# Gate and input tiles of a linear recurrence as seven block products a pair, one norm pass between two models, and gate tiles last

### What does this kernel compute?

```python
# first model, its end
    h = h + gt2[:, None, :] * moe
    return rmsnorm(h, normf_g)

# second model: 16 learned tokens are put ahead (528 columns); each layer is norm, mixer, norm, feed-forward
def griffin_swa_mixer(u, w_in, ...):
    gate, xr, q, k, v = split(u @ w_in)
    xr = causal_dwconv(xr, conv_w, conv_b)
    y_a = gelu(gate) * rg_lru(xr, w_a, b_a, w_x, b_x, lam)   # linear recurrence, 8 blocks of 128
    y_b = swa_sink_alibi(q, k, v, sinks)
    return concatenate([y_a, y_b]) @ w_out

def mamba2_mixer(u, w_in, ...):
    z, xbc, dt = split(u @ w_in)          # z: gate, 2048 wide; xbc: 4096 wide
    xbc = silu(causal_dwconv(xbc, conv_w, conv_b))
    y = ssd_chunked(...)                  # 5 chunks of 104 or 106 tokens here, 8 groups of 4 heads,
                                          # a state carried from chunk to chunk
    y = (y + d_skip * xs) * silu(z)
    yg = y by groups; yg = yg * rsqrt(mean(yg * yg) + EPS)
    return (yg * gate_norm) @ w_out
```

### What does the change do?

Between the models, the norm that ends the first (over 512 columns) and the one that begins the second (over 528) were taken one after the other. Now one pass of squares feeds both: the sum of squares weighted by the squared gain, gathered by TensorE while h is still being updated, gives the combined root by a logarithm and an exponential; the plain sum, added up by GpSimd, gives the root for h itself, and h is scaled after the second model's first convolution. The 16 learned tokens are normed apart, ahead. (`gain_in` is the product of the two gains, `gain_sq` the squared first gain plus 1e-6, `eps2` 1e-12.) Six matmuls that nothing reads stand before. In in0, pairs 1 to 7 go through `seven`; the gates' outputs share banks 5 to 7 in thirds of 176 columns. In in2 the pairs come in the order 2, 8 to 23, 3 to 7, so gate tiles end it. The scan's last chunk no longer makes a state. The functions `lru_tail`, `in0_heads` and those of the attention stay as they were; `seven`, `seven_reads`, `seven_added`, `differences` and `quarters` only move up.

```diff
+IN2_PAIRS = [2, *range(8, 24), *range(3, 8)]
+IN2_LOADED = [U0["in2"] + u for u in (0, 1, *IN2_PAIRS)]
...
+            pe.wait_ge(sem("dn_read"), len(MSTEPS))
+            pe.wait_ge(sem("squares_ready"), SQ0[2] + DT)
+            for k in range(DT):
+                m = pe.matmul(ps[:, 4, 0:META], ones, meta_sq[:, k, :], start=(k == 0), stop=(k == DT - 1))
+            m.then_inc(sem("squares_used"), DT)
+            pe.wait_ge(sem("result_loaded0"), 32)
+            for n in range(6):
+                pe.matmul(ps[:, 6, :], ones, con[:, 0:512], start=True, stop=True)
             pe.wait_ge(sem("moe_ready"), CHUNKS)
-            for k in range(DT):
+            for k in range(DT + 2):
+                if k < DT:
+                    if k >= 2:
+                        pe.wait_ge(sem("moe_added"), k - 1)
+                    for c in range(CHUNKS):
+                        m = pe.transpose(ps[:, k % 2, c * P:(c + 1) * P], moe[:, c, k * P:(k + 1) * P], ident)
+                    m.then_inc(sem("moe_turned"), 1)
                 if k >= 2:
-                    pe.wait_ge(sem("moe_added"), k - 1)
-                for c in range(CHUNKS):
-                    m = pe.transpose(ps[:, k % 2, c * P:(c + 1) * P], moe[:, c, k * P:(k + 1) * P], ident)
-                m.then_inc(sem("moe_turned"), 1)
-            norm_sums(2, False)
-
-
-            norm_sums(3, True)
+                    j = k - 2
+                    pe.wait_ge(sem("squares_ready"), SQ0[3] + j + 1)
+                    pe.matmul(ps[:, 7, :], gain_sq[:, j:j + 1].broadcast_to([P, P]), moe_sq[:, j, :], start=(j == 0),
+                              stop=(j == DT - 1)).then_inc(sem("squares_used"), 1)
+
+            def moe_sums():
+                pe.wait_ge(sem("squares_ready"), SQ0[3] + DT + 1)
+                pe.matmul(ps[:, 6, :], ones, moe_sum, start=True, stop=True).then_inc(sem("squares_used"), 1)
...
+            def lru_gates(i):
+                pe.wait_ge(sem("lru_conv"), i + 1)
+                if i == 0:
+                    pe.wait_ge(sem("lru_loaded"), 32)
+                if i:
+                    pe.wait_ge(sem("lru_sig"), i)
+                for n in range(2):
+                    for s in range(3):
+                        m = pe.matmul(ps[:, 5 + s, LP * n:LP * (n + 1)], w_lru[:, n, i, :],
+                                      x_lru[:, i % 2, s * LP:(s + 1) * LP], start=True, stop=True)
+                m.then_inc(sem("lru_gates"), 1)
+
+            for i in range(LRU):
+                if i == 0:
+                    in0(0)
+                    moe_sums()
+                    in0(1)
+                else:
+                    if i == 1:
+                        pe.wait_ge(sem("tile_read"), q0 + 2 + 2)
+                    unit_wait(n0 + i)
+                    unit, kh = ring[:, (n0 + i) % WSLOTS, :].rearrange("p (x n) -> p x n", x=4), DT // 2
+                    seven(SEVEN["in0"] + i - 1, [columns(unit[:, x, :], kh) for x in (0, 1, 3)], [columns(x, kh) for x in s_in0],
+                          [[u[:, kh * b + kk, HALF * c:HALF * (c + 1)] for kk in range(kh)] for b, c in ((0, 0), (1, 0), (1, 1))],
+                          [[t_in0[:, x, kk, :] for kk in range(kh)] for x in range(4)], HALF, TERMS[3] + 1)
+                if i:
+                    lru_gates(i - 1)
...
+                if n < 2:
+                    pe.wait_ge(sem("seven_added"), 3 * (SEVEN["in2"] + len(IN2_PAIRS) - 1) + 2 + n)
...
-                pe.transpose(ps[0:cnt, b + 1, P:2 * P], B, ident)
+                if c < len(CH5) - 1:
+                    pe.transpose(ps[0:cnt, b + 1, P:2 * P], B, ident)
...
-                pe.matmul(ps[:, 4 + n % 2, 256:512], b_tok[0:cnt, n % 3, :], xdd[0:cnt, n % 2].rearrange("p h n -> p (h n)"),
-                          start=True, stop=True).then_inc(sem("scan_out_done"), 1)
+                if c < len(CH5) - 1:
+                    m = pe.matmul(ps[:, 4 + n % 2, 256:512], b_tok[0:cnt, n % 3, :], xdd[0:cnt, n % 2].rearrange("p h n -> p (h n)"),
+                                  start=True, stop=True)
+                m.then_inc(sem("scan_out_done"), 1)
...
-            norm_squares(2, lambda k: h[:, k, META:T2], lambda k: ("moe_added", k + 1), 0, SEQ)
-            norm_root(2, SEQ)
-
-
             act.wait_ge(sem("weights_loaded"), WEIGHTS)
-            norm_squares(3, lambda k: h[:, k, :], lambda k: ("normed", 2 * DT + k + 1), 0, T2)
-            norm_root(3, T2)
+            act.activation(meta_sq, h[:, :, 0:META], ACT.Square).then_inc(sem("squares_ready"), DT)
+            act.wait_ge(sem("squares_used"), SQ0[2] + DT)
+            act.preload_act_table_set("natural_log_exp_and_others")
+            act.activation(meta_root, ps[:, 4, 0:META], ACT.Ln, bias=eps, scale=1.0 / D)
+            act.drain()
+            act.activation(meta_root, meta_root, ACT.Exp, scale=-0.5).then_inc(sem("root_ready"), 1)
+            for k in range(DT):
+                act.wait_ge(sem("moe_added"), k + 1)
+                act.activation(moe_sq[:, k, :], h[:, k, META:T2], ACT.Square).then_inc(sem("squares_ready"), 1)
+            act.wait_ge(sem("squares_used"), SQ0[3] + DT)
+            act.activation(rs[:, META:T2], ps[:, 7, :], ACT.Ln, bias=eps2, scale=1.0 / D)
+            act.drain()
+            act.activation(rs[:, META:T2], rs[:, META:T2], ACT.Exp, scale=-0.5).then_inc(sem("root_ready"), 1)
+            act.wait_ge(sem("squares_used"), SQ0[3] + DT + 1)
+            act.activation(moe_root, ps[:, 6, :], ACT.Ln, bias=eps, scale=1.0 / D)
+            act.drain()
+            act.activation(moe_root, moe_root, ACT.Exp, scale=-0.5)
...
+                    g = SEVEN["in0"] + i - 1
+                    seven_reads(g, read_in0, HALF)
+                    act.wait_ge(sem("seven_added"), 3 * g + 3)
+                    act.activation(g_lru[:, i % 2, :], g_lru[:, i % 2, :], ACT.Gelu_apprx_tanh)
                     lru_functions(i - 1)
+            act.drain().then_inc(sem("tile_read"), 2 * (LRU - 1))
...
-            for j in range(2, 24):
-                if 2 < j <= zu:
-                    between = lambda: z_silu(j - 1)
-                elif j > zu:
-                    between = lambda: ssm_silu(2 * (j - 1 - zu))
+            for i in range(len(IN2_PAIRS)):
+                before = IN2_PAIRS[i - 1] if i else None
+                if before is None:
+                    between = None
+                elif before < zu:
+                    between = lambda: z_silu(i - 1)
                 else:
-                    between = None
-                seven_reads(SEVEN["in2"] + j - 2, read_up, HALF, between)
-                gate_functions(j)
-                if j > zu:
-                    ssm_silu(2 * (j - 1 - zu) + 1)
-            ssm_silu(2 * (23 - zu))
-            ssm_silu(2 * (23 - zu) + 1)
+                    between = lambda: ssm_silu(2 * (before - zu))
+                seven_reads(SEVEN["in2"] + i, read_up, HALF, between)
+                gate_functions(i + 2)
+                if before is not None and before >= zu:
+                    ssm_silu(2 * (before - zu) + 1)
+            z_silu(len(IN2_PAIRS) - 1)
...
-            norm_apply(2, lambda k: pcol("normf_g", k), lambda k: h[:, k, META:T2], lambda k: h[:, k, META:T2], SEQ)
-
-
-            norm_apply(3, lambda k: pcol("pre0", k), lambda k: h[:, k, :], lambda k: u[:, k, :], T2)
+            dve.wait_ge(sem("root_ready"), 4)
+            for k in range(DT):
+                stt(u[:, k, META:T2], h[:, k, META:T2], gain_in[:, k:k + 1], rs[:, META:T2], mul, mul).then_inc(sem("normed"), 1)
...
+            differences(t_in0, u[:, 0:DT // 2, :], u[:, DT // 2:DT, :], 0).then_inc(sem("terms_ready"), 1)
             for i in range(LRU):
-                dve.wait_ge(sem("tile_read"), q0 + 2 * i + 1 + 3)
+                if i == 0:
+                    dve.wait_ge(sem("tile_read"), q0 + 1 + 3)
+                else:
+                    dve.drain()
+                    seven_added(SEVEN["in0"] + i - 1, read_in0, quarters(g_lru[:, i % 2, :], pad[i % 2][:, 3:], 0), HALF)
                 dve.drain()
                 conv(x_lru[:, i % 2, :], pad[i % 2], CONV_C, lambda t: pcol("lru_w", 8 * t + i), pcol("lru_b", i), T2
                      ).then_inc(sem("lru_conv"), 1)
+                if i == 0:
+                    for k in range(DT):
+                        stt(h[:, k, META:T2], h[:, k, META:T2], pcol("normf_g", k), moe_root, mul, mul).then_inc(sem("normed"), 1)
+                    dve.drain().then_inc(sem("norm_applied"), 2)
                 if i:
                     lru_tail(i - 1)
...
-                if c:
+                if 0 < c < nc5 - 1:
                     for e in range(4):
                         head = 4 * g + e
                         m = stt(st[:, e, :], st[:, e, :], egt2[:, c, head:head + 1], new[:, e, :], mul, add)
-                else:
+                elif c == 0:
                     m = dve.tensor_copy(st, new)
-                m.then_inc(sem("scan_state"), 1)
```

(109 more changed lines are left out.)

140 lines of the change are left out of this document (57 added, 83 removed).

### Where does the old version spend its time?

One profiled execution on the slowest core, in us unless ns is written; L12 is line 12 of the kernel. 1 busy time (PEld: TensorE's weight loads), 2 busy tenths in 40 slices (PEclk: granted clock), 3 DMA queues, 4 the chain that ended last, 5 costly groups with the idle time before them and its releaser, 6 DMA issues.

```text
span 2810.5 us, 36674 instructions
## 1 busy us (share of the span) xinstructions
PE 2599.0 (92%) x13975; PEld 1938.7 (69%) x13975; DVE 1358.3 (48%) x2604; ACT 652.1 (23%) x1455; POOL 701.3 (25%) x658
## 2 busy tenths in 40 slices
PE   6999887789995899999899999999998999999998
PEld 3554683533332687768788888788886687888887
DVE  5565643411113444562656862414657834557832
ACT  2212221111111365531211110222226601111100
POOL 1521220021220000031143431034335630244420
PEclk9999998799998999999999999999999989999999
DMA  6232003389883121011122222222220011222222
GB/s 265 106 135 118 34 1 135 143 329 417 359 331 131 43 75 64 31 46 67 69 90 76 91 90 120 75 90 86 80 90 2 2 60 60 81 84 91 76 120 90
DMA packets 49643, 312.83 MB, mean 111 GB/s; under 512 B 12224, under 2 KB 14528, under 8 KB 18368
## 3 DMA queue, kind: packets, MB, share of 16 engines
q1 hardware_dynamic: 39520, 290.30, 26.8%
q0 software_dynamic: 9216, 17.85, 1.7%
q10 hardware_dynamic: 736, 2.37, 0.2%
HBM read 351.10 MB, written 16.78 MB: 131 GB/s over the span
## 4 chain that ended last, share of the span: by engine, by line
PE 62%; DVE 3%; ACT 1%; DVEq 1%; issue 1%; POOL 0%; ACTq 0%; POOLq 0%
PE ps L1091 33%; PE ps L543 5%; PE ps L1151 5%; PE ps L1131 5%; PE ps L1220 2%; PE ps L1063 2%; PE ps L1128 1%; PE ps L1085 1%; DVE work L1927 1%; PE ps L1034 1%; PE ps L1357 1%; PE ps L1329 1%; PE ps L1020 1%; PE ps L1352 1%; PE ps L1365 1%; DVE u L1927 1%
## 5 line engine op out<-in xcount | busy, mean ns | idle before, releaser
L543 PE MATMUL ps<-u,ring 128*128 128x264 f32 (+2 forms) x928 | 283.7, 465 | 7.9 <-DVE u L1927 5.2
L1091 PE MATMUL ps<-work,ring 128*128 128x264 f32 (+2 forms) x1172 | 275.3, 389 | 2.8 <-DVE work L1927 1.5
L1927 DVE SCALAR_TENSOR_TENSOR work<-tmp,par,work 128x528 f32<-128x528 f32 (+1 forms) x332 | 265.6, 800 | 24.7
L1924 DVE TENSOR_TENSOR work<-work 128x128 f32<-128x128 f32 (+8 forms) x461 | 238.3, 552 | 77.7 <-ACT work L1817 22.4
L1091 PEld LDWEIGHTS ps<-work,ring 128*128 128x128 f32 x1172 | 225.7, 193 | 41.4 <-issue 2.3
L543 PEld LDWEIGHTS ps<-u,ring 128*128 128x128 f32 x928 | 176.7, 192 | 105.5 <-issue 81.5
L1091 PE MATMUL ps<-work 128*128 128x264 f32 (+2 forms) x1012 | 238.0, 383 | 0.0
L1091 PE MATMUL ps<-u,ring 128*128 128x264 f32 (+1 forms) x992 | 229.3, 385 | 0.0
L1091 PEld LDWEIGHTS ps<-work 128*128 128x128 f32 x1012 | 192.6, 190 | 29.4
L1091 PEld LDWEIGHTS ps<-u,ring 128*128 128x128 f32 x992 | 188.5, 190 | 30.4 <-issue 0.4
L2892 POOL TENSOR_TENSOR work<-ring 128x512 f32<-128x512 f32 (+1 forms) x46 | 68.2, 1483 | 478.3 <-PE ps L1091 351.6
(11 more groups left out here) (439 smaller groups left out, 4355.8 us busy)
## 6 DMA issues: line engine op xcount, KB each, us to landing
ring<-in_stream SPq DMA_DIRECT2D x169, 1024.0 KB, 4.9
work<-in_experts SPq DMA_DIRECT2D x25, 2048.0 KB, 14.2
work<-in_experts SPq DMA_DIRECT2D x25, 1024.0 KB, 16.2
ring<-in_experts SPq DMA_DIRECT2D x7, 2048.0 KB, 14.1
ring<-in_experts SPq DMA_DIRECT2D x7, 1024.0 KB, 16.1
work<-rows_out SPq DMA_DIRECT2D x4, 1024.0 KB, 7.9
h<-in_x_fm SPq DMA_DIRECT2D x1, 2048.0 KB, 10.3
rows_in<-work ACTq DMA_DIRECT2D x4, 512.0 KB, 2.6
```

The lines of the kernel that those rows point to most:

```text
L543: m = pe.matmul(ps[:, 2 * (q % 2) + half, at0:at0 + cnt], ring[:, (n + b // 16) % WSLOTS, b % 16 * P:(b % 16 + 1) * P], x[:, lo:lo + cnt], ...
L1091: m = pe.matmul(ps[:, bank, 0:n], w[kk], x[kk], start=fresh and kk == 0, stop=ends and kk == len(w) - 1, skip_group_check=not fresh)
L1924: return dve.tensor_tensor(out, x, y, op)
L1927: return dve.scalar_tensor_tensor(out=out, in0=x, scalar=s, in1=y, op0=op0, op1=op1)
```

### How long did it take before?

| | |
|---|---|
| median of 3 runs | 2813.1 us (2812.12 to 2819.36) |
| profiled execution, its own time | 2812.33 us |
| its span | 2810.5 us |
| TensorE busy | 2599.0 us (92%) |
| VectorE busy | 1358.3 us (48%) |
| ScalarE busy | 652.1 us (23%) |
| GpSimd busy | 701.3 us (25%) |
| mean granted clock of TensorE | 0.959 |
| VectorE, 128x264 sum of a tile and a PSUM bank (112 times) | 424 ns each |
| 2140 to 2160 us, in the state-space scan: TensorE, VectorE, ScalarE, GpSimd busy | 20.00, 17.48, 15.66, 14.61 us |

### Did it help?

Run time went down by 0.82%.

| | before | after |
|---|---|---|
| median | 2813.1 us (2808.06 to 2819.36, 5 runs) | 2788.25 us (2787.11 to 2795.23, 5 runs) |
| ratio, with 95% interval | | 0.9918 (0.9898 to 0.9937) |
| profiled execution, its own time | 2812.33 us | 2788.25 us |
| its span | 2810.5 us | 2786.5 us |
| TensorE, VectorE busy | 2599.0, 1358.3 us | 2585.0, 1376.0 us |

The kernel is faster by 0.8%, 24.9 us by the medians. The forecast was 2771.0 us, within 2761 to 2783, so the direction held and 17 of the 42 us did not come.

What follows compares the result with a forecast made beforehand. The prediction took TensorE, 92% busy, to bound the kernel. Savings of 24 + 1.5 (between the models), 4.5 (recurrence), 8 (before the scan) and 4 (last chunk) made 42 us: 2771 us, range 2761 to 2783.

Steps and rivals of the forecast that it cites:

- the first term: Between the models: one norm pass instead of two saves 24 us, plus 1.5 where the clock stays granted.
- One norm pass instead of two: Between the models: two norms in series become one pass, leaving about 4.5 us of wait; takes off 24 us.
- The sums of squares run along with the updates of h: Between the models: one sum runs along with the updates, and only about 4.5 us of steps follow.
- The clock gives 1 to 2 us: Between the models: 1 to 2 us more saved where the clock stays granted, summed as 1.5.
- Seven products save 14 us, but ScalarE's chain leaves 4 to 5: Recurrence: pairs fall from 16.3 to 15.6 us, held by ScalarE's late read; seven pairs give 4 to 5 us, not 14.
- Gate tiles last remove the 8.0 us wait ahead of the scan: Before the state-space scan: with gate pairs last, TensorE's wait for the last convolution and silu all but goes; 8 us.
- the 1 us more by the clock: Before the state-space scan: perhaps 1 us more by the clock, beyond the 8 us of the removed wait.
- The last chunk loses 4 us: Scan's last chunk: eight groups each lose a 128x256 product and a transpose; ScalarE is then next, so 4 us.
- The strongest way to a slower kernel: Gate pairs' ScalarE and VectorE chain stops overlapping products: some 22 us a pair, 40 us lost, about 2820 us; slower: 0.01.

Runs made afterwards that it cites:

- two variants of it: Changed kernel with GpSimd's first weight sums waiting until u is scaled: 2782.49 us; changed kernel with seven of eight squared-gain products left out: 2788.92 us.

### Why was the prediction partly right and its time wrong?

The forecast was faster, by 42 us; the kernel became faster, by 24.9 us (2813.1 to 2788.25). The gain has four sources, by the lead of the changed kernel's timeline over the other: 11.2 us between the two models, 3.1 in the recurrence's pairs, 7.9 from the order of the gate tiles, 4.1 in the scan's last chunk; some 2 us were lost again in smaller steps between and behind them. **What failed is the first term, foretold at 25.5 us; the others came within 1.5 us of their forecasts.**

- *One norm pass instead of two takes 24 us off the wait between the models, and the clock gives 1 to 2 more.* The wait from the last update of h to the first product did shrink, from 28.1 to 5.1 us (4.5 foretold). The step that failed is the tacit one behind it, that everything around that wait keeps its length. The eight scalings of u, on whose pace TensorE's first products hang, went from 5.5 to 12.4 us, and the first pair of tiles, from its first product to ScalarE's copy of its second tile, from 16.3 to 23.8 us. The change had given GpSimd work in exactly that stretch, the adds of the plain sum of squares and the first weight sums, and the forecast had no term for it. With GpSimd quiet there, the scalings took 5.4 us, the first pair 17.0 and the kernel 2778.51 us. With GpSimd adds put into the kernel before at the same place, the scalings took 11.6 us and the first pair 23.4. Delaying the weight sums alone gave 8.9 us. That is the main cause of the shortfall: VectorE and GpSimd hold each other up at SBUF, the on-chip memory that both read. From the last update of h to that copy it cost 7.8 us (28.9 us, and 21.2 with GpSimd quiet). The 14.3 us between 25.5 and 11.2 are, to a tenth, these 7.8, 2.6 in the updates of h, 1.6 ahead of them, 0.9 for one product that the sum left out, and the 1.5 of the clock.
- The mechanism, as the durations show it: a scaling of 128x512 takes 0.74 us, or 1.75 when a GpSimd add of 128x512 stands beside it (lowest and median of the changed kernel); their starts are 1.67 us apart instead of 0.67. GpSimd's adds grow too, from 1.27 to between 1.4 and 1.7 us. The Trainium skill, page "SBUF — State Buffer", section "Who interferes with whom", says that a VectorE instruction with two SBUF inputs contends with a GpSimd instruction that reads SBUF, since its second input comes through a shared read interface, and that the one that comes later is blocked. By that rule the trace agrees: the scalings and the tile differences have two SBUF inputs and slow down, and the updates of h, which have one input in PSUM (the memory that TensorE writes its sums to), keep their 0.75 us beside a GpSimd add (907.28 us and 914.57 us). In size the trace shows less than a block for the other's whole length: a scaling and an add one behind the other would take 0.67 + 1.27 = 1.94 us, an estimate from their times alone, and a scaling with its add took 1.67.
- *The sums of squares run along with the updates of h.* They do, but not for nothing. Each product with the squared gain takes 0.86 us of TensorE's own order between two groups of transposes, and a block of h takes 1.30 us. The eight updates took 10.7 us instead of 8.1. With seven of the eight products left out they took 7.4. That is 2.6 us that the sum did not have, though leaving these products out did not make the kernel faster in the one run made (2788.92 us). The sum had left out the product for the plain sum as well, 0.86 us in the middle of the first pair.
- *The clock gives 1 to 2 us.* It gave nothing. TensorE waited for each slow scaling (busy 3.75 of the 5 us from 925 to 930), and the granted clock was 0.50 there, the level of 1.2 GHz. In the kernel before it averaged 0.66 over the first 5 us of the same products and was full from 945 us on, with TensorE busy all the time. With GpSimd quiet it averaged 0.69 over the first 5 us, and the first pair less the added product took 16.1 us, against 16.3 before; so the term would have come to nothing without the slow scalings too.
- Some 1.6 us of the missing time lie ahead of the change: the first transpose came at 904.63 instead of 903.01 us, released by VectorE's work behind a DMA, a path that the change leaves alone (it adds the norm of the learned tokens and six matmuls beside it). In the other profiles here, all with this path as it was, that place lay between 897.4 and 906.5 us (905.78 in the kernel before with the added GpSimd work, where that work comes later), so that much lies within chance.
- *Seven products save 14 us, but ScalarE's chain leaves 4 to 5.* Right in mechanism and nearly in size: a pair took the 15.6 us foretold, the fifth of its products began 10.2 us into it (10.3 foretold), TensorE waited 1.14 us in each of six pairs for ScalarE's read, and the pairs gave 3.1 us. The size was off because a pair had been put at 16.3 us before, from durations whose ends overlap, where its gates follow each other at 969.43 and 985.46 us, so at 16.0; and the first of the seven waits 0.76 us for the copy of the tile ahead of it. With ScalarE's read moved ahead of the square root, pairs took 14.25 and up to 16.3 us in turn, and the kernel's time did not change measurably (2786.08 us): VectorE, slowed by a GpSimd add, is next.
- *Gate tiles last remove the 8.0 us wait ahead of the scan.* Right in size: from the last product to the scan's third group 7.7 us instead of 15.7. With the old order alone put back, it was 15.6 us and the kernel took 2798.95 us. But the wait did not quite go: TensorE now starts the first two groups at once, at full granted clock, and then waits 3.83 us ahead of the third, where it had waited 2.27. Behind that wait the granted clock is 0.66 from 2100 to 2105 us. The scan took about 1 us longer than with the old order, so the 1 us more by the clock did not come.
- *The last chunk loses 4 us.* Right: 4.1. A group takes about 2.4 us instead of 2.97; in every second group TensorE waits 0.26 us for VectorE's result, and ScalarE is the busiest engine beside it (19.59 of 22 us from 2187 to 2209).

The strongest way to a slower kernel, that ScalarE's and VectorE's chain would no longer overlap and pairs would take 22 us, did not come: the longest pair of seven products in any run here took 16.3.

### What carries over to other kernels?

Work that moves to an idle engine is not free because that engine is idle: look at what VectorE does in the same microseconds, and if it reads two operands from SBUF on the critical path, start GpSimd's SBUF work behind it. A sum made "along the way" on the bottleneck engine has its price in that loop's period, so work out the period again with it. When one wait is taken out of a chain, find the next one before counting the whole.

### What did the runs show of the hardware beyond the forecast?

- Beside GpSimd adds of 128x512 (1.27 us alone), VectorE's two-input instructions became about 1.0 us longer whatever their own length: 0.74 to 1.75 us for 128x512, and 1.26 to between 2.14 and 2.32 us for 128x1056. So the lengthening did not grow with VectorE's own time. The GpSimd adds that began while the 128x1056 ones ran took 2.10 to 2.28 us.
- A low clock stood beside it: while TensorE waited for slow scalings, the granted clock was 0.50, the level of 1.2 GHz, for at least 5 us between 920 and 930 us in the changed kernel and in two variants of it. In the changed kernel TensorE was busy 2.87 and 3.75 us of the two stretches of 5 us from 920 on. With GpSimd quiet it was busy in both throughout, and the clock was 0.76 from 920 to 925 us and 1.00 from 925 on. The Trainium skill, page "TensorE: Matmul & The Clock Gate", section "What's actually happening", says that the half rate is the default and that TensorE's activity releases it; the trace agrees: in the changed kernel products follow each other without a wait from 930.38 us, and the clock is 0.74 from 930 to 935 us and 1.00 behind it.
- In the kernel before with a busy GpSimd another 6.0 us were lost far behind the added work, with a granted clock of 0.85 instead of 0.93 from 1200 to 1300 us. It was one run, and its cause is not known.
